# Which engine copies the keys and the odd units' transposed probabilities out of PSUM in an encoder layer

## What was changed

The copies of the keys (`PV` to `qkv[..][1]`) and of the odd units' transposed probabilities (`XV` to `probsT[1]`) leave VectorE's program and enter ScalarE's, in the heads and in the dilated steps, in both sequences. The even units' copies were ScalarE's already. The rest is counting of the semaphores.

```diff
--- before.py
+++ after.py
@@ -1018,7 +1018,7 @@
 
         @block.scalar
         def _(act):
-            used = {b: Tally() for b in (PA, PV, XA, O, VB)}
+            used = {b: Tally() for b in (PA, PV, XA, XV, O, VB)}
             t = {**used, "exp": Tally(), "gate": Tally(), "rec": Tally()}
 
             def gather_begin(tile, b, turn):
@@ -1089,6 +1089,7 @@
                 hook = Hooks(hooks, s - 1)
                 hook.begin(0)
                 empty(PA, backwards(qkv[0][0]), src=by_tile(PA), scale=DH ** -0.5)
+                empty(PV, qkv[0][1])
                 empty(PA, valueT)
                 empty(VB, qkv[0][2])
 
@@ -1106,10 +1107,9 @@
                         hook.front(h * (NT // 2), tile, 0)
                         if tile == 0:
                             empty(PA, backwards(qkv[1 - j][0]), src=by_tile(PA), scale=DH ** -0.5)
-                        if tile % 2 == 0:
-                            empty(XA, probsT[0][:, 0:F])
+                        empty((XA, XV)[tile % 2], probsT[tile % 2][:, 0:F])
                         if tile == 1:
-                            used[PV].up()
+                            empty(PV, qkv[1 - j][1])
                         if tile == 2:
                             empty(PA, valueT)
                         if tile == 3:
@@ -1122,8 +1122,7 @@
                         .then_inc(PV.emptied, 1)
                     used[PV].up()
 
-                used[PV].up()
-                heads_of_attention(act, t, {PA: 4, PV: 4, XA: 4, O: 2, VB: 2, "exp": 8}, head)
+                heads_of_attention(act, t, {PA: 4, PV: 4, XA: 4, XV: 4, O: 2, VB: 2, "exp": 8}, head)
                 act.wait_ge(O.filled, used[O].n + 1)
                 used[O].up()
                 act.activation(o_square, O[:, :], ACT.Square).then_inc(o_squared, 1)
@@ -1170,9 +1169,12 @@
                             if u == 0 and not last:
                                 empty(PA, backwards(qkv[1 - at % 2][0]), src=by_tile(PA, following),
                                       scale=DH ** -0.5)
-                            if u % 2 == 0:
-                                width = len(key_tiles(u % NT)) * P if g == 0 else F
-                                empty(XA, probsT[0][:, 0:width], src=XA[:, 0:width])
+                            bank, width = (XA, XV)[u % 2], len(key_tiles(u % NT)) * P if g == 0 else F
+                            if u == (3 if g == 0 else 1) and not last:
+                                empty(PV, qkv[1 - at % 2][1] if following == 0 else
+                                      qkv[1 - at % 2][1].rearrange("p (r i) -> p r i", r=STRIDE),
+                                      src=PV[:, :] if following == 0 else by_tile(PV, following))
+                            empty(bank, probsT[u % 2][:, 0:width], src=bank[:, 0:width])
                             if u == (4 if g == 0 else 1) and not last:
                                 empty(PA, valueT.rearrange("p (t q) -> p t q", q=P), src=by_tile(PA, following))
                             if (g, u) == (0, 5):
@@ -1185,7 +1187,8 @@
                         if g and not last:
                             empty(VB, qkv[1 - at % 2][2])
 
-                used[PV].up((3 * PAIRS - 1) + (3 + PAIRS) + C + C)
+                used[PV].up((3 + PAIRS) + C + C)
+                used[XV].up((3 + PAIRS) + C + 2 * NT)
                 hook.front(0, DIL_HOOKS, 2)
                 hook.back(0, DIL_HOOKS, 2)
                 act.wait_ge(gaps_ready, s + 1)
@@ -1254,6 +1257,7 @@
             act.wait_ge(lam_exp, 1)
             act.activation(lam[:, 2:4], lam[:, 0:2], ACT.Exp).then_inc(lam_exp, 1)
             used[PV].up(1 + WADA_SLABS // 2 + 1)
+            used[XV].up(2 + WADA_SLABS // 2)
             act.wait_ge(x_in, 16)
             norm_root(0, 0, hT)
             act.wait_ge(mod_ready, 1)
@@ -1455,15 +1459,6 @@
                 hook = Hooks(hooks, s - 1)
                 hook.begin(0)
 
-                def key_out(j, g=0):
-                    dve.wait_ge(PV.filled, used[PV].n + 1)
-                    if g == 0:
-                        dve.tensor_copy(qkv[j][1], PV[:, :]).then_inc(PV.emptied, 1)
-                    else:
-                        dve.tensor_copy(qkv[j][1].rearrange("p (r i) -> p r i", r=STRIDE),
-                                        PV[:, :].rearrange("p (i r) -> p r i", r=STRIDE)).then_inc(PV.emptied, 1)
-                    used[PV].up()
-
                 def unit_max(tile, j):
                     at = 384 - tile * P
                     bias_max(tile, [(S[x], x * F, F, zbuf[j][:, at:at + F]) for x in range(2)])
@@ -1471,7 +1466,7 @@
                         .then_inc(maxed, 1)
 
                 used[PA].up(2)
-                key_out(0)
+                used[PV].up()
                 dve.wait_ge(z_in[0], 16 + s * Z_PER_SEQ)
                 unit_max(0, 0)
 
@@ -1498,16 +1493,12 @@
                             head_out(h - 1)
                         if tile < NT - 1:
                             hook.front(h * (NT // 2), tile, 0)
-                        if tile % 2 == 1:
-                            dve.wait_ge(XV.filled, used[XV].n + 1)
-                            dve.tensor_copy(probsT[1][:, 0:F], XV[:, :]).then_inc(XV.emptied, 1)
-                            used[XV].up()
                         if tile == NT - 1:
                             hook.front(h * (NT // 2), tile, 0)
-                        if tile == 1:
-                            key_out(1 - j)
                         hook.back(h * (NT // 2), tile, 0)
                     used[PA].up(2)
+                    used[PV].up()
+                    used[XV].up(2)
                     if not last:
                         dve.wait_ge(z_in[1 - j], turn * 16 + s * Z_PER_SEQ)
                         unit_max(0, 1 - j)
@@ -1585,13 +1576,6 @@
                                 step_max(u + 1, g, pair)
                             for n in ns[:1]:
                                 hook.front_on(n, 1)
-                            if u == (3 if g == 0 else 1) and not last:
-                                key_out(1 - at % 2, following)
-                            if u % 2 == 1:
-                                width = len(key_tiles(u % NT)) * P if g == 0 else F
-                                dve.wait_ge(XV.filled, used[XV].n + 1)
-                                dve.tensor_copy(probsT[1][:, 0:width], XV[:, 0:width]).then_inc(XV.emptied, 1)
-                                used[XV].up()
                             for n in ns:
                                 if n > ns[0]:
                                     hook.front_on(n, 1)
@@ -1607,6 +1591,8 @@
                             dve.wait_ge(dil_exped, t["dil"].n)
                             keep_stats(2, pair)
                 used[O].up(12 * PAIRS)
+                used[PV].up(3 * PAIRS - 1)
+                used[XV].up(6 * PAIRS)
                 used[PA].up(2 * (3 * PAIRS - 1))
 
                 merge_groups(s, hook)
```

## The computation

```python
h = rms_norm(x, g_norm_mix) * (1 + scale1) + shift1
p = h @ w_in                                   # q, k, v of both mixers, two gates
# A) differential attention, 8 heads, two softmax maps of 64 wide queries and keys per head
attn = softmax(s1) - lam * softmax(s2)         # s = q k^T * scale + relative bias, 512 x 512
oa = rms_norm(attn @ v, g_subln) * (1 - lam_init)
# B) dilated sliding windows, 3 groups of 8 heads, dilation 1, 4, 16, banded +-64
o_g, lse_g = dilated_group(q, k, v, window, dilation, bias)
ob = sum(o_g * softmax(lse)_g)
x = x + gate1 * ((sigmoid(ga) * (oa @ w_proj_a) + sigmoid(gb) * (ob @ w_proj_b)) @ w_out)
h = rms_norm(x, g_norm_ffn) * (1 + scale2) + shift2
# PEER: 8 retrieval heads, each picks 16 of 16384 one-neuron experts for every token
u, v = expert_u[experts], expert_v[experts]    # 128 rows of 1024 each, per token
ff = (gelu(h . u) * g) . v
y = rms_norm(x + gate2 * ff, g_final)
```

## Where the time went without the edit

| | |
|---|---|
| median of three runs | 5021.7 us |
| profiled execution, time / span | 5022.7 / 5020.9 us |
| TensorE (PE) busy | 3508.6 us (70%) |
| VectorE (DVE) busy | 2954.6 us (59%) |
| ScalarE (ACT) busy | 967.8 us (19%) |
| GpSimd (POOL) busy | 2664.8 us (53%) |
| DMA moved | 1267.51 MB, mean 252 GB/s |

### Its profile

The page is one execution under the profiler, slowest core; times in us unless marked ns, Lnnn a source line. Parts: engine busy times, 40 slices in busy tenths (PEclk is TensorE's granted clock), DMA queues, the critical chain, the costliest instruction groups (busy, mean ns, idle before and its releaser), DMA issues.

```text
span 5020.9 us, 37993 instructions
## 1 busy us (share of the span) xinstructions
PE 3508.6 (70%) x9014; PEld 1627.1 (32%) x9014; DVE 2954.6 (59%) x6554; ACT 967.8 (19%) x2160; POOL 2664.8 (53%) x2857
## 2 busy tenths in 40 slices
PE   8999998977476666677449634434767767777776
PEld 2445553433233333333214212211222222222222
DVE  1453113028878899888888888994444444434343
ACT  1333221010022332232201111001111111111111
POOL 0000000000076677888878885426777777777776
PEclk9999997988787777787669867767888888888888
DMA  7222221231198888999989997647999999999998
GB/s 256 58 57 54 63 60 40 69 114 35 43 328 287 292 294 312 347 356 355 317 292 387 375 339 267 221 138 283 334 340 347 339 340 342 341 334 339 349 345 309
DMA packets 475556, 1267.51 MB, mean 252 GB/s; under 512 B 56728, under 2 KB 186168, under 8 KB 473120
## 3 DMA queue, kind: packets, MB, share of 16 engines
q0 software_dynamic: 298016, 1084.36, 59.3%
q1 hardware_dynamic: 175680, 176.51, 11.3%
q10 hardware_dynamic: 1728, 5.24, 0.3%
HBM read 1251.11 MB, written 14.84 MB: 252 GB/s over the span
## 4 chain that ended last, share of the span: by engine, by line
POOL 34%; PE 23%; DVE 21%; issue 19%; DMA 2%; ACT 1%; POOLq 1%; DVEq 0%; SPq 0%; ACTq 0%
POOL vrows L627 17%; POOL urows L615 12%; PE bank_pa L680 7%; PE bank_pv L680 6%; DVE vsum L1341 6%; DVE urows L1302 3%; POOL pad_p L594 2%; POOL experts_now L608 2%; PE bank_xv L680 1%; PE bank_xa L680 1%; DMA vrows<-in_expert_v,experts_now 1%; DVE region L1696 1%; DVE region L1708 1%; PE bank_o L868 1%; DVE region L1698 1%
## 5 line engine op out<-in xcount | busy, mean ns | idle before, releaser
L1302 DVE CUSTOM_DVE_ANT_0 urows<-urows,h_tile 128x1024 f32<-128x1024 f32 x1024 | 1239.2, 1226 | 948.0 <-DMA urows<-in_expert_u,experts_now 930.3
L627 POOL DMA_INDIRECT vrows<-in_expert_v,experts_now x1024 | 1204.4, 1176 | 273.1 <-issue 240.8
L615 POOL DMA_INDIRECT urows<-in_expert_u,experts_now x1024 | 1102.8, 1077 | 311.4 <-issue 310.8
L680 PE MATMUL bank_pa<-hT,w 128*128 128x512 f32 x1792 | 852.0, 631 | 199.6 <-DMA w<-in_w_query 138.4
L603 POOL DMA_DIRECT2D experts_tile<-experts x8 | 5.1, 636 | 1439.1 <-DMA shares<-share 1439.1
L701 PE MATMUL bank_s<-vrows,vdiag 128*128 128x512 f32 x1024 | 547.7, 696 | 236.6 <-DMA vrows<-in_expert_v,experts_now 214.7
L1341 DVE SCALAR_TENSOR_TENSOR vsum<-vrows,weights,vsum 128x1024 f32<-128x1024 f32 x512 | 658.5, 1286 | 65.3 <-DMA vrows<-in_expert_v,experts_now 51.6
L680 PEld LDWEIGHTS bank_pa<-hT,w 128*128 128x128 f32 x1792 | 357.9, 204 | 664.1 <-issue 603.4
L701 PE MATMUL bank_o<-vrows,vdiag 128*128 128x512 f32 x512 | 331.3, 734 | 294.7 <-DMA vrows<-in_expert_v,experts_now 283.6
L701 PEld LDWEIGHTS bank_s<-vrows,vdiag 128*128 128x128 f32 x1024 | 223.2, 225 | 561.2 <-issue 435.0
L1035 ACT ACTIVATE vdiag<-ident,weights 128x128 f32<-128x128 f32 x512 | 166.8, 391 | 1142.2 <-DVE weights L1319 1105.2
(11 more groups left out here) (257 smaller groups left out, 3601.4 us busy)
## 6 DMA issues: line engine op xcount, KB each, us to landing
w<-in_w_heads SPq DMA_DIRECT2D x120, 512.0 KB, 6.8
w<-in_w_merge SPq DMA_DIRECT2D x48, 512.0 KB, 4.3
w<-in_w_query SPq DMA_DIRECT2D x32, 576.0 KB, 4.8
urows<-in_expert_u,experts_now POOLq DMA_INDIRECT x1024, 6.1
vrows<-in_expert_v,experts_now POOLq DMA_INDIRECT x1024, 6.3
urows<-in_w_ada SPq DMA_DIRECT2D x8, 1536.0 KB, 8.6
vrows<-in_w_ada SPq DMA_DIRECT2D x8, 1536.0 KB, 8.5
w<-in_w_out SPq DMA_DIRECT2D x16, 512.0 KB, 6.8
```

The source lines that it names most:

```text
L615: pool.indirect_dma_start(out=urows[:, h * GS + k, :], out_offset=None, in_=ins["expert_u"], in_offset=bass.IndirectOffsetOnAxis(ap=now[:, ...
L627: pool.indirect_dma_start(out=vrows[:, h * GS + k, :], out_offset=None, in_=ins["expert_v"], in_offset=bass.IndirectOffsetOnAxis(ap=now[:, ...
L680: mm = pe.matmul(out, lhsT(c), rhs(c), start=(c == 0), stop=(c == n - 1))
L1302: dve.tensor_tensor_reduce(urows[:, j, :], urows[:, j, :], h2_tile[:, b, :], 1.0, 0.0, ALU.mult, ALU.add, dots[:, p, k:k + 1]).then_inc(u_ ...
```

## On the chip

Faster: a run takes 0.68% less time than it did.

The changed kernel takes 4989.98 us (median of four runs, 4982.08 to 4998.55); the kernel before takes 5023.26 us beside it (5019.48 to 5031.45). The ratio is 0.9932 with a 95% interval of 0.9911 to 0.9953, so the change takes 24 to 45 us off. The forecast was 4995 us.

What follows compares the result with a forecast made beforehand. The prediction took VectorE to bind the second sequence's heads beside the gather, and gathered rows its dilated steps. It summed 26 + 5 - 4 = 27 us off 5021.7, giving 4995 us, range 4978 to 5010.

Steps and rivals of the forecast that it cites:

- The main cause: Second sequence's differential heads beside the gather: VectorE binds, busy 85.15 of 100 us; 26 us saved over eight heads.
- The two parts of it: Each head beside the gather: 2.06 us of copies leave VectorE and its 1.21 us wait for transposes goes, together 3.27 us.
- ScalarE had the room: Heads beside the gather: ScalarE is busy 30.82 of 100 us; a copy takes 0.60 us there, nothing on VectorE waits soon.
- 5 us in the dilated steps: Second sequence's dilated steps: about 20 us of copies leave VectorE, but gathered rows set the pace; a quarter counted, 5 us.
- 4 us given back in the heads: Heads beside the gather: faster heads press the DMA queues more, already at 0.91, which gives back about 4 us.
- the first sequence: Without a gather, TensorE is busy 288.96 of 300 us and copies lie beside its projections: 0, give or take 4 us.

## Review

### Why the prediction was right, and which of its steps missed

**The main cause was named rightly.** The gain is made in the eight differential heads of the second sequence, which run beside the gather of the first sequence's experts, and there VectorE's own path sets the time. They went from 507 to 477 us, and GpSimd's waits for VectorE to free the row buffers fell from 67.2 to 42.0 us. With the copies moved in the heads alone the kernel took 4985.8 us, as short as the whole change (4990.0 us); with the copies moved in the second sequence alone it took 4995.3 us, against 5025.8 us without any.

**The two parts of it were priced nearly right.** The forecast counted 2.06 us of copies and one wait of 1.21 us in each head, 16.5 and 9.7 us for eight heads, 26 together; measured were 30. Most heads of the kernel before take 63.6 us, and those of the changed kernel 60.7, 3.0 us less, which is 24 us for eight. When VectorE was given other work of the same length where the copies had been (676 ns each) and ScalarE kept the copies, most heads took 62.7 us: 2.0 us a head are the copies', 0.9 the wait's, close to the 2.06 and 1.21 that were counted. The forecast did not have that in two of the eight heads of the kernel before VectorE stands about 5 us ahead of the second tile's scores, against 1.1 to 1.4 us in most others. These long waits are gone in all three kernels in which VectorE was relieved, which is worth about 7 us, and are still there (3.9 to 4.4 us each) with the other work in the copies' place and with the last tile's copy only put later; why, is open. With the other work the heads as a whole lasted 496 us, 19 more than in the changed kernel, 13.1 of them VectorE's busy time and 5.9 these waits. When nothing was moved and only the last tile's copy was put behind the gather's work, eight waits of 1.2 us for TensorE's transposes became one (9.8 us in total to 1.2), the heads fell to 494 us and the kernel took 5010.5 us.

**ScalarE had the room, and the waits for it hardly changed.** In the heads VectorE waits for it 14.1 us before and 13.7 after, TensorE for its copies 8.2 us before and 9.0 after. It takes 584 to 591 ns for 512 columns where VectorE took 681 to 689. The table of the Trainium skill's page "VectorE: DVE Perf Modes", section "The TRN2 errata — SBUF-src ops pay a fixed extra latency per instruction", gives 120 + 512 cycles at 0.96 GHz and 172 + 512 cycles at 1.2 GHz for a copy out of PSUM, from which we estimate 658 and 570 ns. The trace agrees on the order and roughly on the gap of 88 ns (90 to 105 here), and lies 14 to 31 ns above the estimates. But the faster engine is not the gain; the relief of VectorE is, as the run with other work in the copies' place shows.

**Missed: 5 us in the dilated steps.** The forecast let a quarter of the 20 us of copies there count. None did. The steps last 568 us before and after and 567 or 568 us in the four other kernels, whether VectorE is busy 471 or 490 us in them. The DMA engines move 342 to 344 GB/s, at a share of 0.95 or 0.96, and VectorE's waits for rows and for ScalarE's gelu grew by about as much as its work fell. The reason was stated (the rows set the pace), and it should have been followed to zero. Whether the DMA engines themselves or GpSimd's issuing holds the rows' rate is open: GpSimd waits for VectorE only 11.5 us of these 568 in the kernel before and is otherwise busy or between its own instructions. The Trainium skill's "Perfetto Trace Analysis", section "Optimization Strategy", says that the engine that is most in demand can change between regimes of a kernel. The trace agrees: VectorE sets the pace in the heads, the delivery of the rows in the dilated steps, one stage after the other.

**Missed: 4 us given back in the heads.** The faster heads were to press the DMA queues and lose some of the gain. Their DMA share rose from 0.85 to 0.90 and 299 to 315 GB/s, and none of VectorE's waits there is for rows; nothing was seen to be given back in that stage. The gather still had slack there: GpSimd stood 42.0 us for VectorE's dot products in the changed kernel.

**Not clear: the first sequence.** The forecast was 0 within 4 us, and each kernel has one trace. Behind the first sequence's merge the three kernels with the copies moved in that sequence's heads come to the same matmul earlier than the kernel before by 6.3 us (the change), 3.8 (heads moved only) and 5.9 (other work in the copies' place), the two without by 1.6 and 0.2 us. By these the move is worth about 4 us there (5.3 to 0.9 on average), at the edge of the forecast. The changed kernel's trace comes to the second sequence's heads 15.1 us ahead; the 9 us more were gained in stages whose code the change does not touch, and the next largest such gain is 3.7 us. Why, is open.

**The whole time is less sharp than the stages.** In the profiled executions the changed kernel is only 24 us shorter, since it loses 11 us of its lead again behind the second sequence's merge and some 10 in the lone gather, where the code is the same too. From the end of the dilated steps to the end of the kernel the lead changes by 20 us down in the changed kernel, 0 (heads moved only), 16 down (second sequence only), 6 down (other work in the copies' place) and 7 up (last tile's copy put later). The medians carry the case nonetheless: against the 5025.8 us of the 17 runs without a change the five kernels, in this order, are 36 (33 by the runs beside it), 40, 30, 13 and 15 us shorter, and their heads 30, 31, 31, 11 and 13 us.

The sum of 27 us came close to the measured 33 (24 to 45 by the interval) in part by luck, as its missed terms partly cancel: 5 too much in the dilated steps, 4 taken off in the heads for a give-back that was not seen, another 4 too little there, which the two long waits, not foreseen, more than cover, and perhaps 4 in the first sequence.

### What to carry to other kernels

Work taken from the engine with the longest path was worth about its full length plus the wait that stood in its program ahead of it, but only in the stage in which that engine sets the pace; cut the trace by stage, and count nothing where another limit, here the rows' rate, stays the same. Look in an in-order program for an instruction that waits on another engine ahead of work that is ready: exchanging the two was worth 13 us of 507 here without moving anything. To tell "less work" from "earlier hand-over", give the relieved engine other work of the same length whose result nobody uses, and look at its waits too, as they can move with it (6 of 19 us here).

### What the runs showed of the hardware that was not expected

2.7 us of the changed kernel's lead in the first sequence come with TensorE's clock. As the heads of the first sequence end, TensorE stands still several times for 0.3 to 0.9 us, in part for ScalarE and VectorE, which finish the last head. Then it starts 16 matmuls on the next queries. In the kernel before and in the changed kernel, in the timeline:

```profile
429.86 9.84 PE L680 MATMUL bank_pa<-hT,w 128*128 128x512 f32 x16
```

```profile
428.26 7.13 PE L680 MATMUL bank_pa<-hT,w 128*128 128x512 f32 x16
```

The windows around them (the kernel before, then the changed one) show the granted clock at 0.72 on average, some of the time at the lower of its two levels of 1.2 and 2.4 GHz, against 1.00:

```profile
428.00:440.00 12.00, 12.00 (x23) 5.16 (x24) 5.35 (x12) 2.75 (x6) 0.00 (x0) 0.72 0.17 46
```

```profile
427.00:439.00 12.00, 11.98 (x36) 5.83 (x37) 6.69 (x21) 4.90 (x12) 0.00 (x0) 1.00 0.16 46
```

The lead grows from 1.6 us to 4.3 us within these matmuls. In the other four kernels the window from 424 to 436 us has a clock of 0.86 (copies moved in the heads only), 0.86 (in the second sequence only), 1.00 (other work in the copies' place) and 0.72 (last tile's copy put later), so it is not tied strictly to the move, and part of the first sequence's gain may be chance; each has one profiled execution.
